# Attention of a decoder layer: tiles of two heads of one key group in place of tiles of one head of each, and other places for the second-phase weights

**Profiler page.** How to read it: one execution, slowest core, us unless ns; L and a number is a source line. 1 busy time by engine, 2 the same in 40 slices (tenths; PEclk the granted TensorE clock), 3 DMA queues, 4 the chain that set the end, 5 groups by cost and what they waited for, 6 DMA issues and landing times.

```text
span 336.9 us, 3132 instructions; the slowest of 8 cores (328.2 to 336.9 us)
## 1 busy us (share of the span) xinstructions
PE 218.4 (65%) x1000; PEld 107.9 (32%) x1000; DVE 173.2 (51%) x483; ACT 94.3 (28%) x224; POOL 94.4 (28%) x90
## 2 busy tenths in 40 slices
PE   7889999999998665732726509436508346536561
PEld 6668894567754433300101002001001011011020
DVE  2777340447703471298844697344796344443531
ACT  4566161476611300311214102124112124121110
POOL 0103253101000172040853314443506423346000
PEclk9799999999999795895987556765567855765556
DMA  7999992799995099999799999999999999999940
GB/s 173 282 321 319 341 328 91 250 277 297 317 352 195 0 268 293 348 335 345 233 306 342 332 339 333 342 334 341 322 334 339 335 339 332 339 327 336 310 178 31
DMA packets 15280, 97.32 MB, mean 289 GB/s; under 512 B 1696, under 2 KB 2208, under 8 KB 6432
## 3 DMA queue, kind: packets, MB, share of 16 engines
q0 software_dynamic: 9792, 67.11, 59.9%
q1 hardware_dynamic: 5472, 30.01, 28.4%
HBM read 96.85 MB, written 0.26 MB: 288 GB/s over the span
## 4 chain that ended last, share of the span: by engine, by line
DMA 38%; PE 29%; DVE 11%; issue 9%; ACT 4%; POOL 3%; another core or an unknown queue 3%; SPq 2%; POOLq 0%; DVEq 0%
DMA r<-in_uv,expert 23%; DMA v_rows<-in_uv,expert 6%; DMA t_n<-in_gains 5%; PE ps L604 4%; DVE r L1025 4%; DMA k_raw<-in_w_k 3%; PE ps L570 3%; PE ps L369 2%; POOL v_rows L814 2%; PE ps L455 2%; PE ps L341 2%; PE ps L350 2%; PE ps L349 2%; PE ps L462 2%
## 5 line engine op out<-in xcount | busy, mean ns | idle before, releaser
L604 PE MATMUL ps<-v_rows,rstd_b 128*64 128x512 f32 x140 | 52.7, 893 | 49.4 <-ACT rstd_b L755 45.9
L604 PE MATMUL ps<-r,rstd_b 128*64 128x512 f32 x116 | 43.4, 880 | 42.6 <-ACT rstd_b L755 42.6
L1025 DVE CUSTOM_DVE_ANT_0 r<-v_rows,r 128x1024 f32<-128x1024 f32 x35 | 42.9, 1225 | 35.7 <-DMA v_rows<-in_uv,expert 33.1
L814 POOL DMA_INDIRECT v_rows<-in_uv,expert x32 | 36.3, 1134 | 49.3 <-PE ps L604 44.6
L814 POOL DMA_INDIRECT r<-in_uv,expert x28 | 30.3, 1081 | 68.1 <-PE ps L604 58.5
L1025 DVE CUSTOM_DVE_ANT_0 r<-r 128x1024 f32<-128x1024 f32 x29 | 35.6, 1227 | 25.8 <-DMA r<-in_uv,expert 24.8
L749 ACT ACTIVATE act_out<-act_in,stat 128x2 f32<-128x2 f32 x32 | 9.5, 296 | 136.1 <-DVE act_in L1025 136.1
L604 PEld LDWEIGHTS ps<-v_rows,rstd_b 128*64 128x64 f32 x140 | 11.8, 184 | 88.4 <-ACT rstd_b L755 68.5
L604 PEld LDWEIGHTS ps<-r,rstd_b 128*64 128x64 f32 x116 | 9.7, 185 | 76.5 <-ACT rstd_b L755 63.5
L755 ACT ACTIVATE rstd_b<-tabs,wgt 128x64 f32<-128x64 f32 x64 | 18.8, 340 | 9.6 <-DVE wgt L1037 9.6
L767 POOL TENSOR_TENSOR stat<-stat,half 128x1 f32<-128x1 f32 x3 | 1.7, 553 | 48.2 <-DVE stat L868 48.2
(11 more groups left out here) (185 smaller groups left out, 345.4 us busy)
## 6 DMA issues: line engine op xcount, KB each, us to landing
r<-in_w_q SPq DMA_DIRECT2D x8, 512.0 KB, 11.8
r<-in_w SPq DMA_DIRECT2D x2, 2048.0 KB, 17.9
r<-in_w_out SPq DMA_DIRECT2D x1, 4096.0 KB, 17.3
r<-in_wq SPq DMA_DIRECT2D x2, 2048.0 KB, 18.3
wq_cd<-in_wq SPq DMA_DIRECT2D x2, 2048.0 KB, 29.9
r<-in_xT SPq DMA_DIRECT2D x8, 256.0 KB, 7.3
k_raw<-in_w_k SPq DMA_DIRECT2D x3, 512.0 KB, 7.2
r<-in_w_v SPq DMA_DIRECT2D x1, 1376.0 KB, 14.8
```

What stands on the lines that cost most here:

```text
L604: mm = pe.matmul(ps[g * OWN:(g + 1) * OWN, MIX_BANK, :], spread[:, n % 4, :], v_part(n)[:, g * HALF:(g + 1) * HALF], start=False, stop=(n ...
L814: pool.indirect_dma_start(rows, None, table, bass.IndirectOffsetOnAxis(ap=at, axis=0)).then_inc(got, 16)
L1025: dve.tensor_tensor_reduce(products, u_part(n), h_rep, 1.0, 0.0, ALU.mult, ALU.add, act_in[:, n:n + 1]).then_inc(S["dotted"], 1)
```

**Timings so far.**

- time, median of 3 runs: 336.28 us (336.15 to 341.0)
- the profiled execution: time, span of its slowest core: 338.69 us, 336.9 us
- PE, DVE, ACT, POOL busy: 218.4, 173.2, 94.3, 94.4 us
- gathers (software queue): 67.11 MB, 59.9% of the DMA engines' span
- other loads and stores: 30.01 MB, 28.4%
- chain that ended last: DMA 38%, PE 29%, DVE 11%, issue 9%
- PE busy in 52.7 to 60, 60 to 68, 68 to 76, 76 to 84, 84 to 92, 92 to 104 us: 7.30, 7.94, 8.00, 7.96, 8.00, 11.47 us
- DMA share in the same stretches: 0.05, 0.86, 0.95, 1.03, 1.02, 0.97

**Task.**

```python
a = rms_norm(h, ln1_g)
proj = a @ w_in                  # queries, keys, values, gates
# 8 sparse heads in 2 key groups: compressed, selected and window branch;
# at 512 tokens every selected block is taken and the window holds all keys
o_n = gates[0] * o_compressed + gates[1] * o_selected + gates[2] * o_window
# 8 heads with one key group, a window of 128 tokens and a sink
o_s = swa_attention(q_s, k_s, v_s, sinks, slopes)
h = h + concat(o_n, o_s) @ w_out
hn = rms_norm(h, ln2_g)
# PEER: 8 heads of product keys, 16 of 16,384 experts per token and head
q = hn @ peer_wq                 # then scores against peer_keys, two top-16
act = gelu(einsum(hn, u[experts]))
h = h + einsum(softmax(scores) * act, v[experts])
return rms_norm(h, lnf_g)
```

**Change tried.**

- A tile now holds two heads of the same key group, and two tiles (one for each group) make a pair. The scores of a pair are two products over 64 rows, on row halves of the array, into the two score banks; its outputs are two products with 64 columns of values, on column halves. The zero fill of the queries is gone, and slopes, gates and sinks are laid out to match.
- All steps of TensorE go by pairs (6 in place of 12 steps), and its order is written anew; VectorE shifts both tiles of a pair and then scales two. The output projection's first products move ahead into the attention.
- The rings of probabilities and their transposes grow from 5 to 6 and from 2 to 4 slots.
- `w_out` and the gains get places of their own and are loaded once the projections are done, ahead of `wq`, whose parts go to the places of `w_q` (after the queries) and `w1` (after the hidden layer). `products` moves to the place of the values, and a wait of VectorE on `pq_made` goes away.

```diff
--- before.py
+++ after.py
 BATCH = 2
 STEPS = 12
-P_RING = 5
+PAIR_STEPS = 6
+P_RING = 6
...
 
 def step_of(n):
 
-    return (2, n, SWA_KEYS) if n < PAIRS else ((n - PAIRS) % 2, (n - PAIRS) // 2, SEQ)
+    s, g = divmod(n, 2)
+    return (2, n, SWA_KEYS) if n < PAIRS else (s % 2, 2 * ((s - 2) // 2) + g, SEQ)
+
+
+def pair_of(s):
+
+    kind, tile, width = step_of(2 * s)
+    return kind, tile // 2, width
 
 
 def program(nc, w, out):
@@ -116,14 +124,12 @@
...
     w_q = part(r2, 0, KD, D)
-    wo = part(r2, 0, KD, D)
+    wq = [part(r, i * KD * 512, KD, 512) for r in (r2, r1) for i in range(2)]
     blocks = part(r4, 0, 2, LP, 2 * NB)
     raw_kv = [part(r4, 2 * LP * 2 * NB + i * WRAP, WRAP) for i in range(2)]
     h_rep, hn = part(r4, 0, D), part(r4, D, HALF)
     hT = part(r4, D + HALF, PAIRS, P)
-    products = part(r1, 0, D)
     rest = part(r4, 2 * D + 256, 2, NK)
     cand, crest = part(r4, 2 * D + 512, TOPK * TOPK), part(r4, 2 * D + 768, TOPK * TOPK)
 
@@ -154,10 +160,9 @@
     kcT = sb("kcT", [P, NB])
     vc = sb("vc", [NB, 2, HD])
     t_n = sb("t_n", [P, 2, SEQ])
...
         k_hi, k_lo = sb1("k_hi", [P, 2, KD, P]), sb1("k_lo", [P, 2, KD, P])
         k_landed = sb1("k_raw", [P, 2, KD, P], F32)
         v_hi, v_lo = sb1("v_hi", [P, KD, V_COLS]), sb1("v_lo", [P, KD, V_COLS])
-    wq_cd = sb("wq_cd", [P, 2, KD, 512])
+    wo = sb("wo", [P, KD, D])
+    gains = sb("gains", [P, 2, HALF])
+    gain2, gainf = gains[:, 0, :], gains[:, 1, :]
     v_rows = sb("v_rows", [P, 10, D])
     hot, q_peer = sb("hot", [P, 16, TOPK]), sb("q_peer", [P, 2, P])
     q_nat, hid = v_rows[:, 0, 0:HALF], v_rows[:, 0, HALF:HALF + CMP_HID]
     hidT = v_rows[:, 0, HALF + CMP_HID:].rearrange("p (h q) -> p h q", h=2)
-    t_s = v_rows[:, 3, 0:2 * SWA_KEYS].rearrange("p (s k) -> p s k", s=2)
+    t_s = v_rows[:, 7, :].rearrange("p (s k) -> p s k", s=4)
     cprobsT = v_rows[0:NB, 3, HALF:D].rearrange("p (j q) -> p j q", j=PAIRS)
-    qT = v_rows[:, 4, :].rearrange("p (j s q) -> p j s q", j=PAIRS, s=2)
-    zeros = vals[:, :, :].rearrange("p t c -> p (t c)")[:, 0:P]
-    probsT = v_rows[:, 5, :].rearrange("p (s c q) -> p s c q", s=2, c=TT)
-    wq = wq_ab + [wq_cd[:, i] for i in range(2)]
+    qT = v_rows[:, 4, 0:2 * PAIRS * OWN].rearrange("p (s j t) -> p s j t", j=PAIRS, s=2)
+    vals_flat = vals[:, :, :].rearrange("p t c -> p (t c)")
+    zeros, products = vals_flat[:, 0:P], vals_flat[:, 0:D]
+    probsT = v_rows[:, 5:7, :].rearrange("p a b -> p (a b)").rearrange("p (s c q) -> p s c q", s=4, c=TT)
     k_raw = [k_landed[:, 0], k_landed[:, 1], t_n[:, :, :].rearrange("p s (k c) -> p (s k) c", c=P)]
-    slots = [r2[:, i * 2 * D:(i + 1) * 2 * D] for i in range(4)]
+    slots = [wo[:, 2 * i:2 * i + 2, :].rearrange("p k c -> p (k c)") for i in range(4)]
     slots += [v_rows[:, 2 * i:2 * i + 2, :].rearrange("p k c -> p (k c)") for i in range(5)]
     u_part = lambda n: slots[n % RING][:, 0:D]
...
@@ -226,7 +233,7 @@
     HID_BANK, COMP_BANK, CT_BANK = 4, 4, 4
     scores_ps = lambda n: ps[:, 6 + n % 2, :]
     turned_ps = lambda n: ps[:, (2, 5)[n % 2], :].rearrange("p (c q) -> p c q", c=TT)
-    SWA_BANK, NSA_BANKS, OUT_BANK = 0, (1, 3, 0, 1), 4
+    SWA_BANK, NSA_BANKS, OUT_BANK = 0, (1, 0), 3
     H_SUM_BANK, HT_BANKS = 6, (7, 5)
     PQ_BANK, PQT_BANK, PS_BANK = 1, 2, (6, 4, 3, 5)
     MIX_BANK, F_SUM_BANK = 0, 2
...
@@ -255,18 +262,11 @@
                     copy(blocks[a * HD:(a + 1) * HD, kv, h * 8:(h + 1) * 8, g * NB:(g + 1) * NB],
                          view[:, a, :, h:h + NB]).then_inc(S[f"blocks_put{kv}"], 1)
 
-    def keep_queries(copy, hh):
-
-        r = slice(hh * HD, (hh + 1) * HD)
-        copy(qT[r, :, :, hh * OWN:(hh + 1) * OWN],
-             ps[r, QT_BANK, :].rearrange("p (j s t) -> p j s t", j=PAIRS, s=2)).then_inc(S["qT_kept"], 1)
-
-    def keep_out(act, j):
-
-        act.wait_ge(S["attended"], j + 1)
-        for hh in range(2):
-            r = slice(hh * HD, (hh + 1) * HD)
-            act.copy(oT[r, j, :], ps[r, NSA_BANKS[j], hh * OWN:(hh + 1) * OWN]).then_inc(S["oT_kept"], 1)
+    def keep_out(act, jj):
+
+        act.wait_ge(S["attended"], jj + 1)
+        act.copy(oT[:, 2 * jj:2 * jj + 2, :],
+                 ps[:, NSA_BANKS[jj], 0:P].rearrange("p (i t) -> p i t", i=2)).then_inc(S["oT_kept"], 1)
 
     with ctx, nc.Block() as block:
@@ -306,17 +306,17 @@
             sp.wait_ge(S["rstd_spread"], 1)
             load(w1[:, w1_half(1)], w["w1"][1].rearrange("p (l v c) -> p l v c", v=2, l=LP // 2), w1_in[1])
             load(w2[:, :, :, :], w["w2"].rearrange("p (v h c) -> p v h c", v=2, h=2), w2_in)
-            sp.wait_ge(S["q_made"], 1)
-            load(wo, w["w_out"].rearrange("p (k c) -> p k c", k=KD), wo_in)
             load(keys[:, :, :, :], w["keys"].rearrange("p (h c n) -> p h c n", h=2 * PAIRS, c=2), keys_in)
-            sp.wait_ge(S["hid_made"], 1)
+            sp.wait_ge(S["projected"], 5)
+            sp.wait_ge(S["v_made"], TT)
+            load(wo[:, :, :], w["w_out"].rearrange("p (k c) -> p k c", k=KD), wo_in)
+            load(gains[:, :, :], w["gains"].rearrange("p (a c) -> p a c", a=2), gains_in)
             for i in range(PAIRS):
+                if i == 0:
+                    sp.wait_ge(S["q_made"], 1)
                 if i == 2:
-                    sp.wait_ge(S["projected"], 5)
-                    sp.wait_ge(S["v_made"], TT)
+                    sp.wait_ge(S["hid_made"], 1)
                 load(wq[i], w["wq"][i].rearrange("p (k c) -> p k c", k=KD), wq_in[i])
-            sp.wait_ge(S["shifted"], STEPS)
-            load(t_n[:, :, :], w["gains"].rearrange("p (a c) -> p a c", a=2), gains_in)
             for a in range(OUT_PARTS):
                 sp.wait_ge(S["f_done"], a + 1)
                 cols = slice(a * HALF // OUT_PARTS, (a + 1) * HALF // OUT_PARTS)
@@ -361,13 +361,15 @@
                     mm = pe.matmul(dst, x_lo[:, k, ts], v_hi[:, k, 0:width], start=False, stop=(k == KD - 1))
                 mm.then_inc(S["v_made"], 1)
 
-            def scores(n):
-                kind, j, width = step_of(n)
-                if n >= 2:
-                    pe.wait_ge(S["shifted"], n - 1)
+            def scores(s):
+                kind, jj, width = pair_of(s)
+                if s >= 1:
+                    pe.wait_ge(S["shifted"], 2 * s)
                 kT = (ksT, kwT, kswT)[kind]
-                pe.matmul(scores_ps(n)[:, 0:width], qT[:, j, kind // 2, :], kT[:, 0:width],
-                          start=True, stop=True).then_inc(S["scored"], 1)
+                for g in range(2):
+                    rows = slice(g * HD, (g + 1) * HD)
+                    pe.matmul(scores_ps(g)[:, 0:width], qT[rows, kind // 2, 2 * jj:2 * jj + 2, :], kT[rows, 0:width],
+                              start=True, stop=True).then_inc(S["scored"], 1)
 
             def turn(n):
                 kind, j, width = step_of(n)
@@ -378,40 +380,37 @@
                     mm = pe.transpose(turned_ps(n)[:, c, :], probs[:, n % P_RING, c * P:(c + 1) * P], ident)
                 mm.then_inc(S["p_turned"], 1)
 
-            def out_ps(n):
-
-
-                kind, j, width = step_of(n)
-                return ps[0:HD, SWA_BANK, j * P:(j + 1) * P] if kind == 2 else ps[:, NSA_BANKS[j], 0:P]
-
-            def weigh(n):
-
-
-
-
-                kind, j, width = step_of(n)
-                pe.wait_ge(S["pT_kept"], n + 1)
-                if kind == 0 and j >= 2:
-                    pe.wait_ge(S["oT_kept"], 2 * (j - 1))
+            def out_ps(kind, jj, g):
+
+                bank, at = (SWA_BANK, jj * P) if kind == 2 else (NSA_BANKS[jj], 0)
+                return ps[g * HD:(g + 1) * HD, bank, at:at + P]
+
+            def weigh(s):
+
+                kind, jj, width = pair_of(s)
+                pe.wait_ge(S["pT_kept"], 2 * s + 2)
+                if kind == 0 and jj == 1:
+                    pe.wait_ge(S["oT_kept"], 1)
                 chunks = width // P
-                cols = (slice(0, P), slice(P, 2 * P), slice(2 * P, VALUES))[kind]
                 for c in range(chunks):
-                    mm = pe.matmul(out_ps(n), vals[:, TT - chunks + c, cols], probsT[:, n % 2, c, :],
-                                   start=(c == 0 and (n == 0 or kind == 0)), stop=(n == PAIRS - 1 and c == chunks - 1))
+                    for g in range(2):
+                        at = (g * HD, P + g * HD, 2 * P)[kind]
+                        mm = pe.matmul(out_ps(kind, jj, g), vals[:, TT - chunks + c, at:at + HD], probsT[:, (2 * s + g) % 4, c, :],
+                                       start=(c == 0 and (s == 0 or kind == 0)), stop=(s == 1 and c == chunks - 1))
                 mm.then_inc(S["weighed"], 1)
 
-            def weigh_compressed(j):
+            def weigh_compressed(jj):
 
                 pe.wait_ge(S["cT_kept"], 1)
-                pe.matmul(ps[:, NSA_BANKS[j], 0:P], vc[:, :, :].rearrange("p g d -> p (g d)"), cprobsT[:, j, :],
-                          start=False, stop=True).then_inc(S["attended"], 1)
```

(233 more changed lines are left out.)

**Outcome.** The edit cost 1.5% of the run time.

| | before | changed |
|---|---|---|
| median, 10 runs each | 337.74 us (335.22 to 341.0) | 342.46 us (339.88 to 344.91) |
| ratio, 95% interval | | 1.0149 [1.0108, 1.0191] |
| span of the slowest core in the profile | 336.9 us | 340.0 us |

The change costs 1.5%, about 5 us. The forecast was no change (335.5 us, at most 340.5), made from a time before of 336.3 us. Some executions of every kernel run in a slower state with a lower clock on one die; the medians are of all executions and the ratios of the undisturbed ones alone, so a ratio can differ slightly from that of the medians.

The account below looks back on a forecast made before the run. TensorE was taken to bound the changed stage (52.7 to 103.4 us), the gathers' 67 MB the rest from 116 us. Sum: 336.3 + 2 - 2.5 = about 335.8 us; prediction 335.5 us, range 329.5 to 340.5.

Parts of the forecast that it names:

- The two halves of a pair run at once, on row halves of the array for the scores and on column halves for the values: Attention on TensorE: 64-row products in two banks overlap as 64-column pairs already do; scores took 2 x 1.02 us, values 2 x 1.06.
- TensorE is spared some 10 us: Attention products: four sparse pairs save about 4 x (0.9 + 0.9) us, sliding window 1.9, compressed part 0.6; some 10 us.
- It stands idle for 11 to 12 us, since both score banks belong to one pair and VectorE shifts two tiles before it scales any: TensorE's turns: waits of about 1.75 us at each of the first two pairs, 0.9 and later 2 to 2.8 at others.
- the 1 us at the hidden layer's transposes: At the hidden layer's turn, TensorE stands about 1 us more, counted within the 11 to 12 us.
- So the stage ends 2 us later: End of the output projection: near 105.5 us, 2 us later than the 103.4 us before.
- The clock holds; that it falls was named as the strongest way to a slower time, at 3 to 5 us more, but kept out of the sum: Remaining 31 us of products: a third at a lower clock adds 3 to 5 us, about 341 us; slower by over 2%: 0.09.
- The gains come early and give back 2.5 us: Before the first gather: VectorE's 2.50 us wait for the gains, with work standing behind it, goes away; returns 2.5 us.
- The forward move of the other weights changes nothing: Loads of output weights and wq: moving them forward fills idle DMA, but all had landed before the gathers; no term added.

**Why the prediction was wrong.**

The main cause: in the changed kernel VectorE shifts the next pair of tiles before it scales the last one. TensorE, which had been busy without a gap from the query product to the end of the output projection, now stands idle for 10.6 us on the slowest core, 9.4 of them at the transposes of the probabilities, and these idle times also bring its granted clock down (0.71 and 0.78 in the worst stretches, 1.00 before). The stage between the two products grew from 43.5 us on every core to between 48.2 and 52.9 us. The saved products and the earlier gains make up for part of it, and the time rose from 337.7 to 342.5 us, by 1.5%, where no change had been forecast (335.5 us from 336.3). With VectorE's order alone altered, the changed kernel took 332.4 us where it had taken 339.4 and the kernel before 333.5 us. With filler products in the idle time alone it took 336.8 us. With both it was 1.0% under the kernel before. Fillers are products into unused columns of PSUM that nobody reads; "stage" is the time from the end of the query product to the end of the output projection.

Point by point, each step of the prediction in a few words:

- **The two halves of a pair run at once, on row halves of the array for the scores and on column halves for the values.** Right: a pair's scores over 512 keys take 1.13 us, where one tile took 1.02, and its values 1.09 us against 1.06. The Trainium skill, page "TensorEngine Tiling (Array Packing)", section "Gotcha 1: PSUM Pressure", says that row tiles must write to different PSUM banks; the trace agrees in so far as the pair writes to two banks and does overlap, and no run here tried one bank.
- **TensorE is spared some 10 us.** A little too much. With VectorE's order altered, a core at full clock needs 41.3 us for the stage, 6.2 us of them idle: 35.1 us busy, where it was 43.5 us before. That is 8.4 us. Counted from the start of one group of records to the start of the next, the scores and values (compressed branch included) take 9.4 us less, nearly as forecast; the transposes of the probabilities (5.6 us instead of 5.1) and the other products take 1.0 us more, which the forecast had left out. Why they do is not shown.
- **It stands idle for 11 to 12 us, since both score banks belong to one pair and VectorE shifts two tiles before it scales any.** Right in size: the recorded idle times are 10.5 to 10.8 us on every core of the two profiles, and at full clock the stage with fillers (47.1 us) less 35.1 us of work is 12 us, idle or filled. Most of the places are right too (1.75 and 1.5 us at the first two pairs, 0.9, 2.3 and 1.8 us at later ones); the 1 us at the hidden layer's transposes did not come, and 0.8 us came at the values behind them. Of the two reasons that were given only the second carries the loss: with the shared banks left as they are and VectorE's order altered, 6.2 us of waits are left, and 5.7 us of them are for ScalarE.
- **So the stage ends 2 us later.** This is the first step that failed. At full clock it ends 3.6 us later (47.1 against 43.5 us), by the saving that was put too high.
- **The clock holds; that it falls was named as the strongest way to a slower time, at 3 to 5 us more, but kept out of the sum.** This is the step that decided. The clock fell on all 8 cores in each of two profiles of the changed kernel and on none in the profile of the kernel before, of the one with fillers, or of the one with both. It costs 1.1 us on the least affected core and 5.7 us on the most, and the slowest core is what is timed; between the medians, filling the idle time gave back 2.6 us. The prediction had counted 11 to 12 us of idle time in a stage that had none, and the trace it was made from showed the same query products at 4.92 us instead of 3.67 behind a stretch of waits. On that evidence a lower clock belonged in the likely case and not among the exceptions. The Trainium skill, page "TensorE: Matmul & The Clock Gate", part 1 ("The HAM clock gate"), says that the throttled state is the default and activity releases it; by that rule filling the idle time should keep the clock up, and the run with fillers agrees (1.00 in every window on all 8 cores).
- **The gains come early and give back 2.5 us.** Right in kind: from the residual add to the first gather it is 9.8 to 9.9 us on every core instead of 11.1 to 13.2. In the kernel before, this part alone gave between 0.2 and 1.7 us, 0.3% by the middle of the interval. That is as much as the changed kernel with VectorE's order altered gained over the kernel before (0.3%), so without a steady clock the pairs brought nothing beyond the gains; with the fillers as well they brought some 0.7% more (an estimate, from ratios of separate sets of runs).
- **The forward move of the other weights changes nothing.** The traces show nothing against it: all weights had landed before the first gather in both kernels, and from the first gather to the end it is 214.5 to 221.6 us before and 214.3 to 220.2 us after.

On the slowest core of the profiles the sum reads: 3.6 us of waits net of saved work, 5.7 us of clock, 1.1 us less because the query product ended earlier in that execution, 2.9 us less between the residual add and the first gather; the first gather starts 5.3 us later, which is close to the 4.7 us between the medians.

**What to carry to other kernels.**

When a change takes work from an engine that is busy without a gap, walk the new order of the engines that feed it, and look at what comes first in each: here one reordering of VectorE, with the same instructions, was worth 7 us. If the walk shows that TensorE will stand idle again and again, put the clock into the likeliest case and not into the tail, and price it by the core that is hit most, since the slowest core sets the time. To tell waits from clock, fill the idle time with products that nobody reads: if the kernel gets faster with more work in it, the clock was part of the loss.

**What the runs showed of the hardware that was not expected.**

- Behind idle times of 0.8 to 2.3 us (2.33 us was the longest), the granted clock fell from the upper of its two levels, 2.4 GHz, to the lower, 1.2 GHz. In the stretch where the mean was 0.57, TensorE had stood for 1.65 us, done two transposes (0.44 us) and stood for 0.80 us, and then took 1.98 us for values that take 1.09 us. In the changed kernel the same 4 records of scores took 2.08 us instead of 1.13. In the kernel before, whose stage has no idle time, it stayed at 1.00 on all 8 cores.
- Cores that run the same program with the same waits do not fall alike. With VectorE's order altered, the clock in 76 to 84 us was 1.00 on four cores, 0.79 on two and 0.57 and 0.60 on the others, and the stage took 41.3 to 45.7 us. With the idle time filled, all 8 cores agreed within 0.03 us.
